# Ring units of the second feed-forward in four requests of 32 partitions, each released by a quarter unit of TensorE

**Profiler page.** One profiled execution on the slowest core, in us unless ns is written; L12 is line 12 of the kernel. 1 busy time (PEld: TensorE's weight loads), 2 busy tenths in 40 slices (PEclk: granted clock), 3 DMA queues, 4 the chain that ended last, 5 costly groups with the idle time before them and its releaser, 6 DMA issues.

```text
span 558.9 us, 13244 instructions; the slowest of 8 cores (548.4 to 558.9 us)
## 1 busy us (share of the span) xinstructions
PE 527.5 (94%) x5585; PEld 475.2 (85%) x5585; DVE 381.5 (68%) x694; ACT 214.4 (38%) x433; POOL 42.3 (8%) x54
## 2 busy tenths in 40 slices
PE   5999899999999999999999997989999998889797
PEld 5887899999999999999999996877778688889696
DVE  3859997979798897979798976691499823222200
ACT  4935644444544544544454443542042241011000
POOL 0010000000000000000000000242125710000000
PEclk7999999999999999999999998997999999899989
DMA  8522533333323223333333026939199989787664
GB/s 257 172 73 71 155 116 111 114 114 114 114 93 108 96 73 88 112 114 113 114 112 98 18 77 211 321 117 282 34 314 331 340 307 300 234 250 249 219 206 164
DMA packets 19723, 90.92 MB, mean 163 GB/s; under 512 B 2896, under 2 KB 3792, under 8 KB 13648
## 3 DMA queue, kind: packets, MB, share of 16 engines
q1 hardware_dynamic: 19376, 89.99, 50.8%
q10 hardware_dynamic: 288, 0.09, 0.1%
HBM read 89.44 MB, written 0.62 MB: 161 GB/s over the span
## 4 chain that ended last, share of the span: by engine, by line
PE 78%; DVE 12%; issue 4%; DMA 2%; ACT 2%; POOL 1%; SPq 1%; POOLq 0%; ACTq 0%; DVEq 0%
PE ps L962 14%; PE ps L690 11%; PE ps L692 10%; PE ps L691 10%; PE ps L631 9%; PE ps L632 9%; PE ps L633 9%; DVE score L1468 2%; DVE top L1467 2%; DMA x<-xt 1%; DMA raw_dn<-dn 1%; POOL sqacc L1561 1%; DVE wl L1232 1%; PE ps L894 1%; PE ps L728 1%
## 5 line engine op out<-in xcount | busy, mean ns | idle before, releaser
L690 PE MATMUL ps<-xt_h,wh 128*128 128x256 f32 x288 | 81.5, 283 | 1.3 <-ACT snap L1014 1.3
L692 PE MATMUL ps<-xt_h,wl 128*128 128x256 f32 x288 | 81.5, 283 | 0.0
L691 PE MATMUL ps<-xt_l,wh 128*128 128x256 f32 x288 | 81.5, 283 | 0.0
L631 PE MATMUL ps<-hid,wh 128*128 128x512 f32 x176 | 69.7, 396 | 3.2 <-DVE x L1359 3.2
L632 PE MATMUL ps<-hid,wh 128*128 128x512 f32 x176 | 69.6, 396 | 0.0
L633 PE MATMUL ps<-hid,wl 128*128 128x512 f32 x176 | 69.0, 392 | 0.0
L690 PE MATMUL ps<-xh,wh 128*128 128x256 f32 x216 | 61.3, 284 | 0.8 <-DVE wl L1232 0.8
L691 PE MATMUL ps<-xl,wh 128*128 128x256 f32 x216 | 61.1, 283 | 0.0
L692 PE MATMUL ps<-xh,wl 128*128 128x256 f32 x216 | 61.1, 283 | 0.0
L690 PEld LDWEIGHTS ps<-xt_h,wh 128*128 128x128 f32 x288 | 55.1, 191 | 3.0 <-issue 1.7
L691 PEld LDWEIGHTS ps<-xt_l,wh 128*128 128x128 f32 x288 | 55.1, 191 | 1.3
(11 more groups left out here) (230 smaller groups left out, 987.7 us busy)
## 6 DMA issues: line engine op xcount, KB each, us to landing
raw<-gu SPq DMA_DIRECT2D x44, 512.0 KB, 4.7
ring<-gu SPq DMA_DIRECT2D x18, 1024.0 KB, 11.2
raw_dn<-dn SPq DMA_DIRECT2D x22, 512.0 KB, 5.0
ring<-dn SPq DMA_DIRECT2D x9, 1024.0 KB, 6.8
ring<-win SPq DMA_DIRECT2D x7, 1024.0 KB, 11.5
ring<-wout SPq DMA_DIRECT2D x4, 1024.0 KB, 13.3
x<-xt SPq DMA_DIRECT2D x4, 512.0 KB, 10.1
ring_x<-win SPq DMA_DIRECT2D x2, 1024.0 KB, 13.4
```

The costliest lines, as they stand in the source:

```text
L631: pe.matmul(out, ah, bh, start=first, stop=False)
L690: pe.matmul(out, ah, bh, start=fresh, stop=False, skip_group_check=True)
L691: pe.matmul(out, ah, bl, start=False, stop=False, skip_group_check=True)
L692: mm = pe.matmul(out, al, bh, start=False, stop=last, skip_group_check=True)
```

**Timings so far.**

- time before, median of 3 runs (lowest, highest): 565.08 us (562.31, 566.01)
- profiled execution: its own time: 560.65 us
- span of its slowest core, shown in the profile: 558.9 us
- spans of the eight cores: 548.4 to 558.9 us
- TensorE busy: 527.5 us, 94% of the span
- second feed-forward on TensorE: 463.3 to 556.6 us
- bytes moved by the DMA engines: 90.92 MB, mean 163 GB/s

**Task.**

```python
def swiglu(x, w_gate, w_up, w_down):
    return (jax.nn.silu(x @ w_gate) * (x @ w_up)) @ w_down

x = x + 0.5 * swiglu(rmsnorm(x, ffn1_norm), ffn1_w_gate, ffn1_w_up, ffn1_w_down)
h = rmsnorm(x, mix_norm)
z = h @ w_in                      # conv gates and values, q, k, v, indexer
...
x = x + jnp.concatenate([conv_out, attn], axis=-1) @ w_out
x = x + 0.5 * swiglu(rmsnorm(x, ffn2_norm), ffn2_w_gate, ffn2_w_up, ffn2_w_down)
```

**Change tried.** From unit 30 on, a unit is asked for in four requests of 32 partitions (256 KB) each. A request waits until TensorE has begun a given quarter of a unit of the second feed-forward, counted in the new semaphore `quarter_begun`; the requests are spread evenly over the quarters from unit 16's first to unit 41's third. The slot's own condition, that the unit 15 before has been used, stays. The count that TensorE awaits for a unit follows the four requests.

```diff
-PACED = R_GU + SLOTS
-
-
-def used_before(r):
-
-
-    if r < PACED:
-        return r - SLOTS
-    return min(r - SLOTS + 2 * (r - PACED) // 3, r - 4)
+PACED, PARTS = 2 * SLOTS, 4
+
+
+def quarters_begun(r, part):
+    first, last = PARTS * (PACED - SLOTS + 1 - R_GU), PARTS * (RING_UNITS - 5 - R_GU)
+    n = PARTS * (r - PACED) + part
+    return first + (last - first) * n // (PARTS * (RING_UNITS - PACED)) + 1
...
-        ring_used = sem("ring_used")
+        ring_used, quarter_begun = sem("ring_used"), sem("quarter_begun")
...
         def ring_wait(eng, r):
-            eng.wait_ge(ring_in[r % SLOTS], 16 * (r // SLOTS + 1))
+            turns, paced = r // SLOTS + 1, PACED // SLOTS
+            eng.wait_ge(ring_in[r % SLOTS], 16 * (min(turns, paced) + PARTS * max(turns - paced, 0)))
...
-                before = used_before(r)
+                before = r - SLOTS
                 if before >= 0:
 
                     sp.wait_ge(ring_used, len(HALVES) * (before + 1))
...
-                sp.dma_start(slot_of(r), src).then_inc(ring_in[r % SLOTS], 16)
+                if r < PACED:
+                    sp.dma_start(slot_of(r), src).then_inc(ring_in[r % SLOTS], 16)
+                    return
+                for part in range(PARTS):
+                    rows = slice(P // PARTS * part, P // PARTS * (part + 1))
+                    sp.wait_ge(quarter_begun, quarters_begun(r, part))
+                    sp.dma_start(slot_of(r)[rows, :], src[rows, :]).then_inc(ring_in[r % SLOTS], 16)
...
-            def block2(out, w, at, operand, first, last, done=None):
+            def block2(out, w, at, operand, first, last, done=None, begun=False):
...
+                    if begun and h == 0:
+                        mm.then_inc(quarter_begun, 1)
...
                     block2(ps[:, bank, OUT * m:OUT * (m + 1)], w, 2 * c + m, h2[:, c, :], n == 0, last,
-                           ring_used if last else None)
+                           ring_used if last else None, n % (2 * C // PARTS) == 0)
...
-                           hid2[:, f, :], f == 0, f == NF - 1, done)
+                           hid2[:, f, :], f == 0, f == NF - 1, done, b % (DN_BLOCKS // PARTS) == 0)
```

**Outcome.** New time over old: 1.0175, so slower.

The kernel with quarter requests takes 574.69 us against 565.05 us: ratio 1.0175, 95% interval 1.0131 to 1.022, so it is slower. The forecast was 559.0 us in a range of 551 to 567 us; the time moved the other way. In some executions of any of these kernels the cores of one die run some per cent longer at a lower granted clock; the times here are medians of all executions, the ratios leave those out, so that a ratio is not quite that of the two medians.

A forecast was written before the change was run, and what follows sets the result against it. The second feed-forward was taken as TensorE work delayed by late instructions. Of 9.9 us in six gaps and lowered clock, about 6 were saved, all on the path to the end: 565.1 less 6 is 559.0 us, range 551 to 567.

The forecast's parts named there:

- The gaps were read as late instructions: Second feed-forward: TensorE idles 12.4 us in eight gaps because its own instructions queue behind 1 MB ring transfers.
- A quarter request was costed at 0.8 us: Paced units, from unit 30: transfer that one request puts ahead of an instruction fetch falls from 3.3 us to 0.8 us.
- The new pace of 3.6 us for a unit: Paced stream: one unit per 1.53 units of TensorE, about 290 GB/s; hardly pauses, so some fetches still wait.
- About 6 us were to be saved: Second feed-forward from about 468 us: about 6 of 9.9 us saved, from six gaps (8.2 us) and lowered clock (1.7 us).
- the dips after gaps: Second feed-forward: granted clock fell to 0.67 for 5 us after the 2.52 us gap, costing about 1.2 us more.
- The other side: Paced stream: no pauses, full queue, slow narrow requests, growing gaps; ends near 571 us; slower by over 1% given 0.12.

**Why the prediction was wrong.**

**The main cause.** A request to 32 neighbouring partitions moves data more slowly, so the weight stream of the second feed-forward kept the DMA engines busy without a pause, and TensorE's instructions, which come by the same engines, reached it late. The changed kernel moved 220 to 237 GB/s while its DMA engines were busy (50 us of each of the eight cores), the kernel before 316 to 358 GB/s. With the same requests, size and release, but each to every fourth partition, it was 292 to 321 GB/s, and the time was 558.8 us, 0.9961 times the kernel before (0.9919 to 1.0004), instead of 1.0175 times (1.0131 to 1.022). So about 12 us hang on which 32 partitions a request names. The Trainium skill, page SBUF — State Buffer, section Door 1: The DMA port swizzle, states that partitions 0 to 31 reach 8 of the 16 ports of SBUF, worth about 218 GB/s at best, and that a bit of the partition's number picks the half. This case's traces agree in the main: 220 to 237 GB/s, so a little above the figure, where the measurement stands, and most of the rate back once every fourth partition was named.

**How a slow stream holds TensorE.** The 17 units that come in quarter requests are 17.8 MB; at 229 GB/s they need 78 us, as long as TensorE needs for the whole stage, the second feed-forward, undisturbed (78.5 us when those loads were left out). TensorE does not wait for the weights: in the changed kernel each of these units had landed 5.0 us or more before its first matmul, and when TensorE took old weights and awaited none of its own, with all transfers in place, the stage still took 101.3 us, against 101.0. It waits for its instructions: the gaps stand in the middle of units, 128 matmuls or multiples of that apart, none began after 475 us without those loads, and in the changed kernel all 70 of them ended 0.97 to 1.74 us after a packet of the instruction queue had landed. How long such a packet waits in the DMA engines before it moves was not measured. A gap also delays the release of the next quarters, which TensorE's progress sets; that TensorE and the stream so slow each other to a common pace is an inference.

**Point by point.**

- The gaps were read as late instructions, not late weights: right, as the stage on old weights and the landings of the instruction packets show.
- A quarter request was costed at 0.8 us, the rate of whole units applied to 32 partitions. This step failed: it is the cost of a request. At 229 GB/s 256 KB take 1.14 us, and a unit takes 4.6 us instead of 3.3.
- The new pace of 3.6 us for a unit, 290 GB/s, was called close to what the engines move. It was 27% over what they moved in this shape. From there the stream has no pauses, and an instruction packet always meets busy engines.
- About 6 us were to be saved. With every fourth partition, where the stream moved about as was assumed, the six cores at full clock had 9.9 us of gaps against 11.4 before, and their stage took 87.9 us against 89.5. So the even release was worth some 1.5 us, and that term was too large even without the failed step.
- Two cores there ran at a granted clock of 0.81 of full speed and took 92 us for the stage, and one of them was the slowest core; the time fell by only 0.4%, within its uncertainty. A clock lowered for so long was in no term of the sum, which knew only the dips after gaps.
- The other side had been named: narrow requests landing slowly and gaps growing, 571 us, with a chance of 0.12 for slower by over 1%. The time came out there, at 574.7 us, and by slow narrow requests; but the gaps grew on two cores only, to 17.5 and 17.9 us. On the other six they stayed at 11.4 us in the mean, and the matmuls ran longer at the clock of 0.81, which that sentence did not name.

**Rivals that fell.** The even release is not the cause: with the release of the kernel before and the same narrow quarters the kernel took 576.7 us, 1.0276 times the kernel before. Nor is the size: quarters of 128 partitions by 512 columns took 564.7 us, 1.006 times (1.003 to 1.0089). The lower clock alone is not: in the changed kernel two cores never fell to 0.81 and took 102 us for the stage, as long as the six that did, with longer gaps (17.5 and 17.9 us against 8.2 to 15.4). And at 0.81 too the narrow requests cost time: those six took 98.7 to 104.5 us with 11.4 us of gaps in the mean, where two cores at 0.81 with every fourth partition took 92 us with 4.4 and 4.2 us. Nor does such a clock seem to need the change: in four executions of the kernel before, known by their mean clocks alone, one pair of cores had a mean clock of 0.961 to 0.967 over the span, as the pairs at 0.81 have with quarters by columns and with every fourth partition, and they took 560.8 to 562.1 us against that kernel's median of 561.76 us.

**What stays open.** Why the granted clock falls to 0.81 on pairs of cores in some executions, what each pair does to bring it about, and why six cores did so in the changed kernel's profiled execution; why quarters by columns are slower than every fourth partition (on core 1, 6616 packets against 2403 in 50 us and 281 against 295 GB/s while busy stand beside it; neither was varied by itself).

**What to carry to other kernels.**

If a load is to be cut into smaller requests, cut it by columns, or by every n-th partition, and not by a block of neighbouring partitions: here the block cost about a quarter of the DMA rate (220 to 237 GB/s while busy against 292 to 321). Neither of the better cuts made this kernel clearly faster than whole units. Before pacing a stream near the rate that the engines show, ask for the rate of the very shape that is to be requested, as the rate of whole 128-partition units says nothing of 32. Where gaps stand in the middle of work that has all its data, look at the distance between them in instructions, and at when packets of the instruction queue land: here a saturated stream cost time though each of its units landed 5.0 us or more ahead of its use.

**What the runs showed of the hardware.**

- A load to 32 neighbouring partitions ran at 220 to 237 GB/s while the 16 DMA engines were busy, one to every fourth partition at 292 to 321 GB/s, with packets of the same size.
- TensorE's instructions came in packets of 16 KB (24 packets, 0.39 MB, in the last 159 us of the kernel before). In the changed kernel the gaps at their boundaries reached 3.9 us, and each ended 0.97 to 1.74 us after a packet had landed; without the loads none began after 475 us. The Trainium skill, page Runtime: NRT & Kernel Launch, section Instruction fetch mechanics, states blocks of 16 KiB or 256 instructions and calls the cost of crossing a boundary mostly hidden. The size agrees; that the cost is hidden holds here only while the DMA engines are not busy.
- The granted clock stood at 0.81 for some 50 us or more on pairs of cores (0 and 1, 2 and 3, 4 and 5, or 6 and 7), while TensorE was working and loads ran beside it; after single gaps it fell to 0.5, which is 1.2 GHz, for a few microseconds (the 0.67 from 482 to 487 us in the kernel before is the mean of a fall to 0.5 and of full clock). The Trainium skill, page TensorE: Matmul & The Clock Gate, Part 1, names a current limit of 13/16 that takes a whole die. The level agrees; the traces show pairs, with other cores of the die at 1.00 at the same time.
